# Issuing the first expert block's row gather inside the routing block

### What does this kernel compute?

```python
def routed_expert_ffn(t, expert, gate, w1, w3, w2):
    ...
    slot = pad_start[se] + jnp.arange(n_assign, dtype=jnp.int32) - start[se]
    ...
    slot_tok = jnp.full((n_slots,), n_tok, jnp.int32).at[slot].set(stok)
    slot_gate = jnp.zeros((n_slots,), gate.dtype).at[slot].set(sgate)
    ...
    t_pad = jnp.concatenate([t, jnp.zeros((1, d), t.dtype)], axis=0)
    xs = t_pad[slot_tok].reshape(n_blocks, EXPERT_BLOCK, d)

    def expert_block(args):
        xb, e = args
        return (jax.nn.silu(xb @ w1[e]) * (xb @ w3[e])) @ w2[e]

    ys = lax.map(expert_block, (xs, block_expert)).reshape(n_slots, d)
    ys = ys * slot_gate[:, None].astype(ys.dtype)
    return jnp.zeros((n_tok + 1, d), t.dtype).at[slot_tok].add(ys)[:n_tok]
```

### Which lines change?

The gather of the first block of slots moves from the head of the expert block into a new GpSimd program in the routing block. There it waits for the stores of the token rows and for a new semaphore, `table_ok`, that VectorE raises after it has written `slot_tok`. The tile `xg` and the semaphore `gathered` move to the object that both blocks share. GpSimd's wait for the rows, `pool.wait_ge(gathered, 16)`, stays in the expert block.

```diff
@@ def stage_route
+        @block.gpsimd
+        def _(pool):
+            bound = pool.to_reg(NPAD - 1)
+            for u in range(2):
+                pool.wait_ge(F.stored[u], 16 * ((T + 1 - u) // 2))
+            pool.wait_ge(table_ok, 1)
+            pool.indirect_dma_start(out=R.xg[:, :], out_offset=None, in_=A["s_rows"][:, :],
+                                    in_offset=bass.IndirectOffsetOnAxis(ap=R.slot_tok[:, 0:1], axis=0),
+                                    bounds_check=bound).then_inc(R.gathered, 16)
...
             link(dve.tensor_copy(R.slot_tok[:, 0:MBLK], pl[2][:, 0:MBLK]))
+            dve.sem_inc(table_ok, 1)
             dve.wait_ge(exp_ok, 2)
@@ def stage_experts
+    gathered = R.gathered
...
-    xg = c.sb("xg", [P, D])
+    xg = R.xg
...
-            gather(0, R.slot_tok[:, 0:1])
             last = last_block(pool)
             pool.wait_ge(gathered, 16)
             pool.sem_inc(xg_ok, 1)
@@ def layer_moe
+    R.xg = X.sb("xg", [P, D])
     R.size = X.used
+    R.gathered = G.sem(f"moe{layer}_gathered")
@@ def value_weights
-    X.sb("room", [P, 2 * DK * DE + DE // P * D + 4 * DK * DE])
+    X.sb("room", [P, R.size])
```

More of the change, by code:

```diff
@@ L678, in stage_route @@
     S = G.sem
-    (chain, exp_in, exp_ok, both_ok, count_ok, hot_ok, tok_ok) = (S(f"{tag}_{n}") for n in (
-        "chain", "exp_in", "exp", "both", "counted", "one_hot", "slot_tok"))
+    (chain, exp_in, exp_ok, both_ok, count_ok, hot_ok, tok_ok, table_ok) = (S(f"{tag}_{n}") for n in (
+        "chain", "exp_in", "exp", "both", "counted", "one_hot", "slot_tok", "table"))
     c = Ctx(nc, tag + "_")
@@ L846, in stage_experts @@
     xg_ok = S(f"{tag}_x_rows")
-    (blank, zero_ok, passed, index_ok, gathered, xt_ps, xh_ok, xl_ok, a_ok, b_ok, silu_ok, hid_ok, hid_ps, hh_ok, hl_ok,
+    gathered = R.gathered
+    (blank, zero_ok, passed, index_ok, xt_ps, xh_ok, xl_ok, a_ok, b_ok, silu_ok, hid_ok, hid_ps, hh_ok, hl_ok,
      y_ok, ys_ok, stored) = (S(f"{tag}_{n}") for n in (
-         "blank", "zero", "passed", "index", "gathered", "x_transposed", "x_high", "x_low", "w1_product", "w3_product",
+         "blank", "zero", "passed", "index", "x_transposed", "x_high", "x_low", "w1_product", "w3_product",
          "silu", "hidden", "hidden_transposed", "hidden_high", "hidden_low", "w2_product", "rows", "stored"))
```

### What does the profiler show before the change?

The page is one execution under the profiler, slowest core; times in us unless marked ns, Lnnn a source line. Parts: engine busy times, 40 slices in busy tenths (PEclk is TensorE's granted clock), DMA queues, the critical chain, the costliest instruction groups (busy, mean ns, idle before and its releaser), DMA issues. The chain is left out here.

```text
span 2381.7 us, 35809 instructions
## 1 busy us (share of the span) xinstructions
PE 2230.7 (94%) x12388; PEld 1971.5 (83%) x12389; DVE 1271.1 (53%) x2049; ACT 996.3 (42%) x1589; POOL 301.4 (13%) x222
## 2 busy tenths in 40 slices
PE   7999999699999997999999999998996999999991
PEld 7999988678888886879999999996786788888880
DVE  4434442556547655427545555453665545567455
ACT  5111122345547654212443444445453445566442
POOL 0000000001111101113222222113000000110003
PEclk9999999799999998999999999999997999999995
DMA  5011121447769975542333334426524575788676
GB/s 188 27 54 54 45 105 45 177 185 293 289 228 378 379 264 143 202 129 96 125 86 113 120 111 127 126 77 228 202 79 172 200 271 200 290 302 305 252 229 251
DMA packets 212379, 425.57 MB, mean 179 GB/s; under 512 B 34864, under 2 KB 87856, under 8 KB 208944
## 3 DMA queue, kind: packets, MB, share of 16 engines
q1 hardware_dynamic: 191360, 349.90, 42.1%
q0 software_dynamic: 12416, 45.09, 5.5%
q10 hardware_dynamic: 8496, 29.13, 3.0%
HBM read 349.10 MB, written 85.48 MB: 182 GB/s over the span
## 5 line engine op out<-in xcount | busy, mean ns | idle before, releaser
L1115 DVE TENSOR_TENSOR raw_low_w<-raw_w,raw_high_w 128x2048 fp32r<-128x2048 f32 x128 | 287.2, 2285 | 24.3 <-ACT raw_high_w L1020 24.2
L1723 PE MATMUL hd_pj<-lb_xh,lr_wh 128*128 128x384 f32 (+1 forms) x768 | 270.7, 352 | 3.5 <-PEq L1381 3.5
L1723 PE MATMUL hd_pj<-lb_xh,lr_wl 128*128 128x384 f32 (+1 forms) x768 | 252.6, 329 | 0.0
L1723 PE MATMUL hd_pj<-lb_xl,lr_wh 128*128 128x384 f32 (+1 forms) x768 | 252.5, 329 | 0.0
L1020 ACT ACTIVATE raw_high_w<-raw_w 128x2048 fp32r<-128x2048 f32 x120 | 223.1, 1911 | 25.7 <-DMA raw_w<-in_expert_w 25.7
L1115 DVE TENSOR_TENSOR e_wl_w<-raw_w,e_wh_w 128x2048 fp32r<-128x2048 f32 x62 | 139.3, 2288 | 157.6 <-ACT e_wh_w L1020 157.6
L229 PE MATMUL cv_pp<-lx_xh,lx_wh 128*128 128x384 f32 (+1 forms) x576 | 189.4, 329 | 3.0 <-DVE lx_wl L420 3.0
L229 PE MATMUL cv_pp<-lx_xh,lx_wl 128*128 128x384 f32 (+1 forms) x576 | 188.5, 327 | 0.0
L229 PE MATMUL cv_pp<-lx_xl,lx_wh 128*128 128x384 f32 (+1 forms) x576 | 188.5, 327 | 0.0
L943 PE MATMUL e_pa<-raw_high_w,e_xh 128*128 128x512 f32 x424 | 167.1, 394 | 12.1 <-DVE e_xl L1125 8.4
L943 PE MATMUL e_pb<-raw_high_w,e_xh 128*128 128x512 f32 x424 | 170.3, 402 | 0.0
(11 more groups left out here) (290 smaller groups left out, 4671.3 us busy)
## 6 DMA issues: line engine op xcount, KB each, us to landing
raw_w<-in_expert_w SPq DMA_DIRECT2D x96, 2048.0 KB, 11.8
s_ys<-e_ys ACTq DMA_DIRECT2D x50, 512.0 KB, 6.3
s_ys<-e_zero SPq DMA_DIRECT2D x32, 512.0 KB
lr_wr<-in_w_heads SPq DMA_DIRECT2D x32, 512.0 KB, 5.5
mg_og<-s_og SPq DMA_DIRECT2D x24, 520.0 KB, 4.5
h<-in_conv_w_in_t SPq DMA_DIRECT2D x7, 1536.0 KB, 6.5
s_og<-hd_ob SPq DMA_DIRECT2D x16, 520.0 KB, 6.0
hd_vb<-out_o_v SPq DMA_DIRECT2D x16, 512.0 KB, 7.1
```

The costliest lines, as they stand in the source:

```text
L1115: op = dve.tensor_tensor(wl[m][:, k, :], raw[m][:, k, :], wh[m][:, k, :].bitcast(F32), ALU.subtract)
L1723: mm = pe.matmul(pj[x % 2][:, 0:cn], w[:, q % 2, k, :], v[:, k, c0:c0 + cn], start=(k == 0 and m == 0), stop=(k == DK - 1 and m == 2))
```

### How fast was the old version?

| | before |
|---|---|
| median of 3 runs | 2383.04 us |
| the profiled execution, its own time | 2383.66 us |
| its span in the trace | 2381.7 us |
| PE busy | 2230.7 us (94%) |
| PEld busy | 1971.5 us (83%) |
| DVE busy | 1271.1 us (53%) |
| ACT busy | 996.3 us (42%) |
| POOL busy | 301.4 us (13%) |
| mean granted TensorE clock | 0.966 |

### Did it help?

New time over old: 1.0042, so close to no change.

The kernel became slower: 2394.74 us median of 7 runs (2388.38 to 2397.33) against 2383.74 us (2378.06 to 2385.84) for 7 runs of the kernel before. The ratio is 1.0042, with a 95% interval of 1.0033 to 1.0051, which is 7.9 to 12.2 us.

The account below looks back on a forecast made before the run. TensorE was taken to bound the kernel; GpSimd's added drain would make all engines leave each routing block 4.3 to 6.5 us later, 8.6 to 13 us over two layers, giving 2393.5 us, range 2385 to 2397.5 us.

Parts of the forecast that it names:

- The gather can start only when the last store of rows is in: End of routing block: gather waits for the last token-row store, starts about 460.5 not 461.60, takes 0.96 not 2.92 us.
- The time from the end of the issue to the landing: Early gather in the routing block: issued by 461.5, rows landed about 3.1 us later, hence 464.6.
- The drain holds the block until between 464.7 and 466.9: End of routing block, layer 0: GpSimd's added drain waits for the gather's landing and ends between 464.7 and 466.9.
- The upper end: Routing block's drain until 466.9: adds the 2.1 to 2.3 us a drain took even after a loop with landings waited for.
- All engines leave 4.3 to 6.5 us later: End of routing block: all engines leave 4.3 to 6.5 us later than at 460.4.
- the fillers move along with their 6.85 us: After the routing block: TensorE's 34 filler transposes start later by the same delay and still take 6.85 us.
- Two layers give 8.6 to 13 us: Whole kernel: the later routing-block ends of both layers together cost 8.6 to 13 us.
- nothing behind absorbs it: Behind the routing blocks: no slack to absorb the delay, since TensorE is 94% busy.
- the two places: The routing-block ends of layer 0 and layer 1, the only stages counted, together 8.6 to 13 us.
- All of the loss comes from the late end: Routing blocks: theory tested by the experiments that all time lost comes from their late end; a late end alone gives 2394 +- 3 us.
- The fillers, not the gather, set the start of the first transposes: After the routing block: the 6.85 us of fillers set the first real transposes at 468.10; an earlier gather alone gains nothing.

### Why was the prediction right?

The prediction was 2393.5 us, and 2394.74 us were measured. The main cause of the loss is that GpSimd's drain at the end of the routing block waits until the rows of the gather have landed, and that every engine waits for that drain. It took 4.6 and 4.7 us in the changed kernel, from the moment at which the block would have ended, and its end falls together with the landing, at 464.8 us in layer 0 and 1844.0 us in layer 1. With the first gather put back at the head of the expert block and the new waits kept, the drain took 0.04 us and the kernel was as fast as before (ratio 0.9997, 0.9988 to 1.0006). With the gather early but its landing waited for inside the block, the drain took 0.13 us, the block ended as late as in the change, and the kernel was as slow (ratio 1.0046, 1.0031 to 1.006).

Point by point:

- *The gather can start only when the last store of rows is in, about 460.5 us, and is then cheaper.* It started at 460.37 and took 1.20 us instead of 2.92. On the dear one the Trainium skill, "SBUF — State Buffer", section "Who interferes with whom", says that a VectorE operation with two inputs in SBUF contends with a GpSimd instruction that reads SBUF. The traces agree: the issue that took 2.92 us began during the first of two like subtractions that VectorE ran from 461.19 for 4.45 us in all, and ended 1.1 us behind the end of that first one; the two early gathers of the changed kernel, with VectorE standing, took 1.20 and 1.07 us. The time from the end of the issue to the landing was put at 3.1 us and measured 3.2.
- *The drain holds the block until between 464.7 and 466.9.* It ended at 464.8, the lower end. The upper end came from a price of 2.1 to 2.3 us that GpSimd's drain has at the end of the expert block, behind a loop that waits for every gather. With an additional gather at the start of the routing block, landed long before its end, the drain there took 0.14 us, so that price does not belong to a drain behind a gather; what the 2.1 us behind the loop are was not tested.
- *All engines leave 4.3 to 6.5 us later, and the fillers move along with their 6.85 us.* The end moved by 4.5 us, from 460.4 to 464.9, and in layer 1, against SyncE's last wait, from 0.3 to 4.8 us. But the fillers took 6.00 and 5.89 us instead of 6.85 and 6.57, so the first transposes came only 3.6 us later in layer 0 (471.72 against 468.10) and 3.9 us in layer 1 (1850.83 against 1840.55, less the 6.4 us by which that layer's slot table was already later). The fillers' shorter time was not in the sum, and whether it comes from the change is open: in other kernels' executions they took 5.30 to 6.85 us.
- *Two layers give 8.6 to 13 us, nothing behind absorbs it.* Measured were 7.9 to 12.2 us by the interval. The traces show 7.5 us of it at the two places. The other 3.7 us between the two spans (11.2 us) lie outside them, above all in the stretch from the expert products of layer 0 to the slot table of layer 1: 1359.6 us before, 1362.4 after. That stretch took 1358.2 us with the waits alone, 1358.8 us with a delay in place of the gather, 1359.4 us with the additional gather at the start of the block and 1361.0 us with the gather early and its landing waited for. It is longer in the two kernels with the real gather early, but these are single executions, and the time of one kernel alone varies by 8 us from run to run (2378.06 to 2385.84 before); whether any of it belongs to the change stays open. That the forecast came within 1.3 us is therefore partly luck: the two places that the sum counted gave 7.5 us, less than its 8.6, and its upper half rested on a price of the drain that was not there; the rest came from stages that it did not contain.
- *All of the loss comes from the late end.* A delay of 4 us by GpSimd in place of the gather, with the real gather issued later, gave 1.0037 (1.0023 to 1.0051). That agrees with it, and leaves room for some 5 us of something else.
- *The fillers, not the gather, set the start of the first transposes, so an earlier gather alone is worth nothing.* This was too strong. In the trace before it held, but the two end almost together: with the waits alone, the fillers once took 5.30 us, and TensorE waited 1.27 us for the rows. An early gather could have saved about a microsecond in such an execution, an estimate from that wait, and far less than the 4.5 us by which the block's end moved.

### What carries over to other kernels?

In this kernel a gather that GpSimd issues belongs to the block in which it is issued: the drain at the block's end does not end before the landing (464.8 us for both in layer 0), so an issue moved ahead of such a meeting point turns the transfer's latency from something that overlaps with the next block into a wait for all engines. Before moving an issue forward, ask what meets between the old and the new place, and whether the thing that consumes the data was waiting for it at all; here it hardly was, because fillers of nearly the same length ran beside it. The drains of other blocks in the same trace, set against the landing of the last transfer, tell the price in advance: in the kernel before, the drain of the last block ended at 2367.0 us, 0.8 us behind the landing of its last gather at 2366.2.

### What did the runs show of the hardware that was not expected?

TensorE's 34 fillers, the same instructions each time, took 5.30 to 6.85 us, and a longer stop before them did not make them slower: after 8.28 us of standing they took 6.00 us, after 3.78 us they took 6.85. Nor is there a rule the other way: with the new waits alone they took 5.30 us after 3.52 us of standing (layer 1), and with the delay 6.78 us after 7.48 us (layer 1). The granted clock over the 20 us around them (455 to 475 us), in the view of stretches, was 0.69 before and 0.62 after. The columns are the stretch, its length, the busy time of PE, PEld, DVE, ACT and POOL, the granted clock, the share of the DMA engines and GB/s. The kernel before:

```profile
455.00:475.00 20.00, 15.77 (x86) 14.77 (x87) 12.25 (x18) 8.43 (x6) 4.14 (x3) 0.69 0.64 221
```

The changed kernel:

```profile
455.00:475.00 20.00, 11.44 (x71) 11.01 (x71) 8.61 (x17) 4.69 (x4) 3.71 (x3) 0.62 0.46 158
```

Both stretches lie between the two levels of 1.2 and 2.4 GHz, that is, part of each ran at the lower one. Read in stretches of 0.1 us, the clock is 0.50, the lower level, when the fillers begin, and steps to 1.00 while they run: in the kernel before at 467.4 us, 0.8 us before they end at 468.3; in the changed kernel at 470.2 us, 1.7 us before they end at 471.9; with the delay at 466.5 us, 2.4 us before they end at 468.9. The fillers are the shorter, the more of them runs at the upper level. What sets the moment of the step no run here shows.

A further surprise was that an additional gather of 0.5 MB at the start of each routing block, whose rows nobody used, cost 4.5 us in all (ratio 1.0019, 2.1 to 6.7 us by the interval), although its rows had landed long before the block's end: SyncE's wait for the store, which ends the block, was over at 461.8 us and not at 460.6 as with the new waits alone.
